# Two borders of a fused decoder layer on eight cores: bias products behind the first unit of u, the mix two units behind, the samples' silu awaited where it is read

**Trace summary.** How to read it: one execution, slowest core, us unless ns; L and a number is a source line. 1 busy time by engine, 2 the same in 40 slices (tenths; PEclk the granted TensorE clock), 3 DMA queues, 4 the chain that set the end, 5 groups by cost and what they waited for, 6 DMA issues and landing times.

```text
span 1203.0 us, 19242 instructions; the slowest of 8 cores (1199.2 to 1203.0 us)
## 1 busy us (share of the span) xinstructions
PE 1132.6 (94%) x6974; PEld 625.6 (52%) x7058; DVE 567.7 (47%) x929; ACT 378.0 (31%) x610; POOL 148.4 (12%) x259
## 2 busy tenths in 40 slices
PE   1689999998999999999999999999999999999997
PEld 0356557554555555555555555555544455555443
DVE  1346456686874444344447652222254322222687
ACT  2344255542332555511126641111100011111222
POOL 3113000232662000011101111000000100000000
PEclk9889999999999999999999999999999999999999
DMA  9974892501521212455664046222200442120133
GB/s 182 231 184 70 175 215 48 136 22 37 96 54 19 36 36 36 111 129 88 98 131 129 1 70 110 35 36 40 36 1 1 63 78 36 31 35 14 72 121 122
DMA packets 43730, 95.25 MB, mean 79 GB/s; under 512 B 21588, under 2 KB 22868, under 8 KB 42968
## 3 DMA queue, kind: packets, MB, share of 16 engines
q0 software_dynamic: 13536, 51.39, 26.3%
q1 hardware_dynamic: 26360, 36.61, 10.1%
q10 hardware_dynamic: 3744, 6.03, 1.4%
HBM read 129.80 MB, written 17.04 MB: 122 GB/s over the span
## 4 chain that ended last, share of the span: by engine, by line
PE 84%; DMA 7%; DVE 3%; ACT 3%; issue 2%; POOL 1%; SPq 0%; DVEq 0%; ACTq 0%; POOLq 0%
PE ps L376 75%; PE ps L501 5%; DMA W<-wp 3%; PE ps L373 3%; DMA x<-xg 2%; ACT sqj L725 1%; DVE ps L919 1%; DMA xg<-stg 1%; DMA xin<-xc 1%; DVE X L919 1%; ACT xnb L725 1%; PE ps L496 0%; POOL rstd L1331 0%; ACT h L725 0%; ACT S L725 0%
## 5 line engine op out<-in xcount | busy, mean ns | idle before, releaser
L376 PE MATMUL ps<-h,W 128*128 128x384 bf16 (+1 forms) x1738 | 325.5, 348 | 5.5 <-DVE X L919 4.4
L376 PE MATMUL ps<-hT,W 128*128 128x384 bf16 (+1 forms) x1571 | 315.8, 349 | 8.1 <-DVE hT L925 3.8
L376 PEld LDWEIGHTS ps<-h,W 128*128 128x128 bf16 x1760 | 172.2, 98 | 155.9 <-issue 7.3
L376 PEld LDWEIGHTS ps<-hT,W 128*128 128x128 bf16 x1600 | 153.9, 98 | 133.7 <-issue 12.7
L919 DVE TENSOR_TENSOR act<-ps,sg 128x384 bf16<-128x384 f32 (+1 forms) x110 | 67.3, 612 | 255.2 <-PE ps L376 251.8
L725 ACT ACTIVATE sg<-ps 128x384 f32<-128x384 f32 (+1 forms) x110 | 58.6, 533 | 350.7 <-PE ps L376 350.6
L376 PE MATMUL ps<-W,act 128*128 128x512 bf16 x732 | 160.6, 379 | 0.8
L1293 POOL DMA_DIRECT2D W<-wp x86 | 46.5, 549 | 683.4 <-PE ps L376 660.5
L376 PEld LDWEIGHTS ps<-W,act 128*128 128x128 bf16 x748 | 73.2, 98 | 88.1
L725 ACT ACTIVATE sgt<-ps,vecT 128x384 bf16<-128x384 f32 (+1 forms) x80 | 49.4, 623 | 158.5 <-PE ps L376 124.4
L919 DVE TENSOR_TENSOR ps<-ps,GT 128x1024 f32<-128x1024 f32 x51 | 62.9, 1233 | 75.6 <-PE ps L376 75.6
(11 more groups left out here) (107 smaller groups left out, 970.1 us busy)
## 6 DMA issues: line engine op xcount, KB each, us to landing
W<-wp POOLq DMA_DIRECT2D x82, 512.0 KB, 8.8
X<-xc SPq DMA_DIRECT2D x17, 512.0 KB, 16.1
y<-X SPq DMA_DIRECT2D x17, 512.0 KB, 2.6
xin<-xc SPq DMA_DIRECT2D x15, 512.0 KB, 8.9
xg<-stg ACTq DMA_DIRECT2D x8, 576.0 KB, 11.4
x<-xg SPq DMA_DIRECT2D x8, 576.0 KB, 10.4
adaw<-wada POOLq DMA_DIRECT2D x4, 1024.0 KB, 25.0
taps<-wp POOLq DMA_DIRECT2D x3, 512.0 KB, 12.5
```

Of the source, the lines that this page charges most:

```text
L376: return e.matmul(out, lhsT=lhsT, rhs=rhs, start=k == 0, stop=k == last)
```

**Starting point.**

- time, median of 3 runs: 1207.44 us (1206.99 to 1207.98)
- span of the profiled execution, slowest core (4): 1203.0 us
- span of the other cores: 1199.2 to 1202.5 us
- PE busy in it: 1132.6 us (94%)
- DVE, ACT, POOL busy: 567.7, 378.0, 148.4 us
- v to u, from the last block of v to unit 2: 289.20 to 298.95 us
- A to B, from unit U = 40 on: 494.58 us

**Computes.**

```python
proj = h @ w_in + b_in
z, glu_in, gates = jnp.split(proj, [2 * W_A, 2 * W_A + 2 * W_B], axis=-1)
z = jax.nn.gelu(z)
u, v = jnp.split(z, 2, axis=-1)
v = layernorm(v, ln_v_g, ln_v_b)
# spatial_gating: w = tril(w_s), per chunk of 128 positions and group of 256 channels
mixed = jnp.einsum('gts,bcsgd->bctgd', w, vr) + b_s
a = (u * mixed) @ w_pa + b_pa
glu = ga * jax.nn.sigmoid(gb)
cv = causal_depthwise_conv(glu)
bb = jax.nn.silu(layernorm(cv, ln_c_g, ln_c_b)) @ w_pb + b_pb
merged = jax.nn.sigmoid(g_a) * a + jax.nn.sigmoid(g_b) * bb
x = x + gate1 * (merged @ w_o)
```

**Change tried.** It has three parts.

1. PE makes the four bias products (now in `mix_sums()`) behind unit 0 of u, not ahead of it, and on DVE `mix_bias(0)` stands ahead of the last row tile's `v_rows(16)`.
2. The mix of unit u runs behind unit u+2, not u+1; the last two mixes run after the loop.
3. The samples' silu is made in two halves of four activations, behind the sigmoid of U = 39 and behind that of U = 40 (`a_si` 33 and 34). Unit 0 of B waits for `a_si` 32, unit 8 of B for 34, and so does the first conditioning panel.

```diff
-        e.wait_ge(p_ws, 3)
-        for kind in range(2):
+        def mix_sums():
+
+            e.wait_ge(p_ws, 3)
             e.wait_ge(a_v, NTT)
-            mm(bank(2 * kind), onesb, (WT, WTS)[kind].rearrange("p g t -> p (g t)"), 0, 0)
-            mm(bank(2 * kind + 1), onesb[32:34, :], BR[32:34, kind * 512:(kind + 1) * 512], 0, 0).then_inc(pe_bt, 1)
+            for kind in range(2):
+                mm(bank(2 * kind), onesb, (WT, WTS)[kind].rearrange("p g t -> p (g t)"), 0, 0)
+                mm(bank(2 * kind + 1), onesb[32:34, :], BR[32:34, kind * 512:(kind + 1) * 512], 0, 0).then_inc(pe_bt, 1)
+
         e.wait_ge(v_cs, 16)
...
             ins.then_inc(pe_u, 1)
-            if u >= 1:
-                mix(u - 1)
+            if u == 0:
+                mix_sums()
+            if u >= 2:
+                mix(u - 2)
+        mix(NG - 2)
         mix(NG - 1)
...
             elif u == 0:
-                e.wait_ge(a_si, 33)
+                e.wait_ge(a_si, 32)
+            elif u == 2 * (NST - 1):
+                e.wait_ge(a_si, 34)
...
                 n = N_B + 6 * pair + 2 + i
+                if i == 0:
+                    e.wait_ge(a_si, 34)
...
-            if br == 0 and u == 39:
+            if U in (NG - 1, NG):
                 e.wait_ge(pe_lt, 33)
-                for k in range(KC):
+                for k in range(4 * (U - NG + 1), 4 * (U - NG + 1) + 4):
                     ins = act(S[:, 16, k, :], PS3[0][:, k, :], AF.Silu, bias=vcol(k, R_LCB), scale=vcol(k, R_LCG))
                 ins.then_inc(a_si, 1)
...
+        mix_bias(0)
         v_rows(16)
-
-        for kind in range(2):
-            mix_bias(kind)
+        mix_bias(1)
```

**Estimate beforehand.** PE was taken as the bound, busy 1132.6 of 1203.0 us, so its gaps count in full. Gains of 1.47 + 2.22 = 3.69 us from 1207.44 gave 1203.8 us, range 1201.8 to 1206.4.

**After the run.** Change in run time: -0.48%.

The changed kernel takes 1202.39 us, the kernel before, run beside it, 1207.64. Some executions of most kernels here, two of these six of the changed one among them, were disturbed on one die or both (a much lower granted clock); the 1202.39 is the median with them, but they and the cores of such a die are left out of all ratios and of all that follows. The median of the other four is 1202.17. Their ratio to the kernel before is 0.9952, with a 95% interval from 0.9938 to 0.9965: 5.8 us less, 4.2 to 7.5. The prediction was 1203.8 us, with a range from 1201.8 to 1206.4. The time lies in the range, nearest to case (c).

What follows compares the result with a forecast made beforehand.

Steps and rivals of the forecast that it cites:

- case (c): Rival: the last core in most runs paid 1.7 us for slow clock at A to B, gains it too; 1202.1 us, chance 0.10.
- v to u, 1.47 us: Border from v to u: PE's two gaps, 3.07 us together, become one of 1.60 us before unit 2, gaining 1.47 us.
- the margins of `v_cs` (0.6 us) and bsb (0.87 against 0.9): Border v to u: unit 0's wait for `v_cs` ends 0.6 us early; bsb has a margin of 0.9 us against DVE.
- The stage of u follows and doesn't lead: Stage of u: mixes one unit later cost nothing, since DVE waits for PE for 9.0 us there.
- Case (f): Rival: later mixes in the stage of u delay ut, product and ug; 0.15 us each gives 1209.8 us, chance 0.06.
- A to B, 2.22 us: Border from A to B: the branch block no longer waits for the samples' silu and starts at 496.31, gaining 2.22 us.
- The margin at the gate block of U = 43: Branch B: the sigmoid of U = 41 frees the bank at 503.97, wanted at 504.96, so 1.0 us to spare.
- The table loads: ACT between A and B: two added loads, 2.6 us in all, lie beside PE's work and cost it nothing.
- Case (e): Rival: table switches cost ACT more than their row between sigmoids of U = 39 and 41; 1207.9 us, chance 0.05.
- case (b): Rival: the clock falls before unit 2 on the core that ends last, costing 1.7 us; 1205.5 us, chance 0.13.
- the clock changes nothing on the core that ends last: Part of the main forecast of 1203.8 us, chance 0.60: slow clock behind gaps adds nothing on the last core.
- the 4.4 us between span and median: Step from sum to time: the runs' median lies 4.4 us above the profiled span of 1203.0 us, taken as fixed.

Runs made afterwards that it cites:

- parts 1 and 2 alone: Kernel before with bias products behind unit 0, DVE's new order and the later mix, samples' silu as before: 1202.92 us, ratio 0.9975.
- three units behind: Changed kernel with u's units in banks 4 to 7, mixes in banks 0 to 3, each mix three units later: 1199.01 us, ratio 0.9943 (five executions).
- doubled silus: Changed kernel with each of the samples' eight silus made once more into a scratch tile ahead of the real one: 1202.60 us (one execution).
- part 3 alone: Kernel before with only the samples' silu halved and PE's waits for it moved: 1202.37 us, ratio 0.9973.
- set 2: Second group of runs on one chip: kernel before 1206.28 us and again 1205.93, changed kernel again 1200.15 us, ratio 0.9952.
- one group: Changed kernel with all eight samples' silus together behind the sigmoid of U = 40, two table loads fewer: 1200.88 us, ratio 0.9958.

**Why the prediction was right, and where it was off.**

The direction, the range and the working of both borders held. Point by point:

- **v to u, 1.47 us.** The stretch became 1.5 us shorter with parts 1 and 2 alone. The new gap was 1.59 us against 1.60. DVE's time for eight bt, 2.15 us, and the margins of `v_cs` (0.6 us) and bsb (0.87 against 0.9) came as said.
- **The stage of u follows and doesn't lead.** Behind unit 2 no wait of PE appeared in it, and even three units behind there was none. Case (f) fell on that.
- **A to B, 2.22 us.** 2.2 on every core. The margin at the gate block of U = 43 was 0.98 us, and the doubled silus measured it as 1.0.
- **The table loads** cost 1.28 us each and nothing behind them: in the doubled version the load at 497.53 is followed by the sigmoid at 498.82, 0.01 us after its end. The drain of which the Trainium skill's "ScalarE: Activation LUTs" (section "What ACT_TABLE_LOAD costs") speaks isn't seen between the load and the activation, nor ahead of the load (the silu before it ends at 497.51). By that page the halves would have cost PE some 4.5 us, an estimate (4 x 1.38 less the 1.0 to spare; the prediction has 4.6). Case (e) fell on that.
- **Falls of the clock before unit 2**, case (b): none on 24 cores (the changed kernel twice, parts 1 and 2 alone), though the gap is 1.59 us. Before, it fell on 6 of 16 cores behind the first gap, and on 5 of 8 with part 3 alone, in the shadow of the wait for bt: within each kernel the stretch is the same on all cores to 0.2 us.
- **What failed** is the step from the sum to the time, at two places. The first is that "the clock changes nothing on the core that ends last". I read it from core 4 of one execution and gave case (c) 0.10; but with falls on 9 of 16 cores, and the slowest of eight as the metric, the core that ends last is mostly one that had a fall. This term, 0, was mis-sized: a fall costs 1.7 us on a core that has it, 1.0 on the mean core and up to 1.7 on the slowest, and that covers the 1.6 us between 3.7 and 5.3 (2.1 by the ratio, whose interval begins at 0.5). The time lies in the range because the range was drawn to reach below (c); the forecast itself had nothing for this term. The second is the 4.4 us between span and median, which I took as fixed. It is 1.0 us fixed, and 3.4 us by which that profiled execution was better than the median. Whether that is luck isn't shown: the six times of the kernel before beside the result are all 1206.69 us or more, and the changed kernel too took 2.0 us more there than in set 2, so the profile may stem from a quicker chip. Had I put 1207.44 - 1.0 = 1206.4 beside the span of 1203.0, it would have told me that core 4 there doesn't stand for a typical slowest core.

What stays open: how the 1.6 us divide, exactly, between the mean core and the maximum, since the intervals of the times are 3 us wide; and why the clock falls on one core and not on the next behind the same gap. And something was taken back elsewhere: at the step to the second half of the feed-forward (the wait of 2.8 us for X) the clock fell on 12 of 16 cores in the two profiles of the changed kernel and on 5 of 16 before, at the same wait. In the version with banks exchanged and the mix three behind it was none of 8 and 3 of 8, with part 3 alone 2 of 8. No run here says why.

**What to carry to other kernels.**

When the metric is the slowest of several cores, price a gap by its length on every core and then by what it does now and then: here a slow clock of 1.7 us behind one gap, on 9 of 16 cores, comes to 1.0 us on the mean core, and in the kernels without the gap the slowest core stands another 0.8 us nearer to the mean. Compare the profiled span with the median of the times before making a sum against it; what lies between isn't all fixed, and says how far that one execution stands for the others. Ask of each wait which rows its reader needs: the whole 2.2 us here lay in where one wait stood, and cutting the work that it waited for into halves bought nothing.

**What the runs showed of the hardware.**

The same wait of PE, 2.06 to 2.08 us as printed, was followed by a lower clock (1.2 GHz for a while, 1.7 us lost) on 9 cores of 16, and in another kernel with the same wait on none of 8. The length of a wait doesn't order the cases: the wait for vr at v to u, 1.3 us as printed, was followed by a fall on 11 of 24 cores (the kernel before twice, part 3 alone), the wait for bt, 1.4, by none on 32 (the changed kernel twice, parts 1 and 2, one group), and the wait for sgt, 1.6, by none on 8. The products with 128 rows of ones and those with 2 (`ps<-WT,onesb`, `ps<-BR,onesb`) in turn start 0.32 us apart (293.46, then 294.73 for the block behind the four), where matmuls of 512 columns otherwise start 0.216 apart. It is 1.27 us for the four behind a unit of u as well as behind a wait (292.41 to 293.68).
